# Three RMS norms of a transformer trunk, pipelined by token segments across their stage boundaries

## The edit

Three norms are changed: the one before the first feed-forward ("gla"), the one between the layers ("ffn0") and the one before the second feed-forward ("swa"). The last slab of the stage ahead is computed by token segments: both output chunks of the first segment, then each output chunk of the second. The segments are context and latent for the first two norms, and the two halves of the latent tokens for the third. The residual, squares, sum, square root and reciprocal are done for each segment by itself. The sums over partitions are spread at once by two matmuls of an all-ones 128x128 matrix (one with the running sum, one with the last squares), so that the root and the reciprocal run on the spread row; the column sums and the diagonal are gone. The first slab of the next stage also goes by segments. The weight split of the slab after it is done among the second segment's chunks, and the first two units of each feed-forward are peeled from their loops. For the third norm the normed activations and the feed-forward's intermediate lie at other places of the memory. The final norm keeps its old form.

```diff
+    def edge_ps(b0, ch, p, sg):
+        if p == 0:
+            return bank(b0, 256 * (1 - ch), 256)
+        return bank(b0 + 1 + ch, 0, sg[1] - sg[0])
+    def sum_ps(p, sg):
+        return bank(6, 256, 256) if p == 0 else bank(7, 0, sg[1] - sg[0])
...
+        def edge_slab(n, stage, rhs, parts, kc=8, turns=None):
+            s, b0, e = n % 2, slab_banks(n), EDGE[stage]
+            pe.wait_ge(wlo_ok, n + 1)
+            pe.wait_ge(out_free[s], n // 2)
+            for p, chs in ((0, (0, 1)), (1, (0,)), (1, (1,))):
+                for k in range(kc):
+                    if p == 0 and k == 2 and turns is not None:
+                        unit_turn(turns)
+                    if p == 1 and chs == (0,) and k == 3:
+                        sum_spread(stage, 0, parts[0])
+                    x_hi, x_lo = rhs(k)
+                    for ch in chs:
+                        blk = slice(ch * P, (ch + 1) * P)
+                        for j, (w, r) in enumerate(((w_hi, x_hi), (w_hi, x_lo), (w_lo, x_hi))):
+                            last = mm(edge_ps(b0, ch, p, parts[p]), w[s][:, k, blk], r(parts[p]),
+                                      k == 0 and j == 0 and (p == 1 or ch == 0), k == kc - 1 and j == 2, skip=p == 0)
+                last.then_inc(slab_done if chs == (1,) else ed_done, 1)
+        def first_slab(n, stage, l, parts, turns=None):
+            s, b0 = n % 2, slab_banks(n)
+            pe.wait_ge(wlo_ok, n + 1)
+            pe.wait_ge(out_free[s], n // 2)
+            for p, sg in enumerate(parts):
+                for k in range(DC):
+                    if p == 0 and k == 4:
+                        sum_spread(stage, 1, parts[1])
+                    if p == 1 and k == 2 and turns is not None:
+                        unit_turn(turns)
+                    pe.wait_ge(h_ok, H_BASE[l] + 8 * p + k + 1)
+                    for ch in range(2):
+                        blk = slice(ch * P, (ch + 1) * P)
+                        o = seg(b0, ch, sg) if sg in (CTX, LAT) else bank(b0 + 1 + ch, 256 * p, 256)
+                        for j, (w, r) in enumerate(((w_hi, 0), (w_hi, 1), (w_lo, 0))):
+                            last = mm(o, w[s][:, k, blk], h_of(l, r, k, sg),
+                                      k == 0 and j == 0 and not (sg == CTX and ch == 1), k == DC - 1 and j == 2,
+                                      skip=sg != LAT)
+            last.then_inc(slab_done, 1)
+        def sum_spread(stage, p, sg):
+            e = EDGE[stage]
+            pe.wait_ge(ae_ok, 2 * e + p + 1)
+            mm(sum_ps(p, sg), ones[:, :], ssq[:, sg[0]:sg[1]], True, False, skip=True)
+            pe.wait_ge(qe_ok, 4 * e + 2 * p + 2)
+            mm(sum_ps(p, sg), ones[:, :], sq[1][:, sg[0]:sg[1]], False, True, skip=True).then_inc(be_done, 1)
...
-        def norm(tiles):
-            m = stats_no[0]
-            stats_no[0] += 1
-            statistics(m, tiles)
-            spread(m, tiles, lambda a, b: dgl[:, a:b, :])
...
-        pe.wait_ge(mod_ok, F0 + 1)
-        norm(range(TILES))
-        ffn(0, F0, BOTH, 2)
-        norm(range(TILES))
-        slab(KV0, 0, h_in, BOTH, k_wait=h_wait(2, 2))
+        ffn(0, F0, BOTH)
+        first_slab(KV0, "ffn0", 2, BOTH)
         for n in range(Q0, Q0 + 4):
...
                 pe.wait_ge(ex_ok, NS)
                 pe.wait_ge(pa_ok, NS)
                 pe.wait_ge(so_ok, 8)
-            slab(n, 0, so_in, (LAT,))
-        norm(range(2, TILES))
-        ffn(1, F1, (LAT,), 1)
+            if n < F1 - 1:
+                slab(n, 0, so_in, (LAT,))
+        edge_slab(F1 - 1, "swa", so_in, (LAT_A, LAT_B))
+        ffn(1, F1, (LAT,))
...
+        def edge_square(stage, p, ch, sg):
+            e = EDGE[stage]
+            act.wait_ge(xe_ok, 4 * e + 2 * p + ch + 1)
+            act.wait_ge(sum_ok, X_BASE[stage] + 5 + ch)
+            act.activation(sq[ch][:, sg[0]:sg[1]], xT[:, 6 + ch, sg[0]:sg[1]], ACT.Square).then_inc(qe_ok, 1)
+        def edge_std(stage, p, sg):
+            e = EDGE[stage]
+            act.wait_ge(be_done, 2 * e + p + 1)
+            if p == 0 and e > 0:
+                act.wait_ge(h_ok, H_BASE[e + 1])
+            act.activation(rs_bc[:, sg[0]:sg[1]], sum_ps(p, sg), ACT.Sqrt, bias=eps_t[:, 0:1], scale=1.0 / D)\
+               .then_inc(ve_ok, 1)
+        def edge_modulate(l, p, sg, sh, chs):
+            for ch in chs:
+                act.wait_ge(t_ok, H_BASE[l] + 8 * p + ch + 1)
+                act.activation(h_of(l, 0, ch, sg), tmp[ch % 2][:, sg[0]:sg[1]], ACT.Identity,
+                               bias=mods[:, sh + ch, int(sg == CTX):int(sg == CTX) + 1]).then_inc(hh_ok, 1)
+        def edge(stage, l, parts, sh, late, row=None):
+            for ch in range(2):
+                edge_square(stage, 0, ch, parts[0])
+            edge_std(stage, 0, parts[0])
+            edge_modulate(l, 0, parts[0], sh, range(4))
+            edge_square(stage, 1, 0, parts[1])
+            edge_modulate(l, 0, parts[0], sh, range(4, DC))
+            edge_square(stage, 1, 1, parts[1])
+            edge_std(stage, 1, parts[1])
+            if row is not None:
+                unit_row(row)
+            edge_modulate(l, 1, parts[1], sh, range(4))
+            split(late)
+            edge_modulate(l, 1, parts[1], sh, range(4, DC))
...
+        def edge(n, stage, l, parts, gate, sc, nw, sh, late):
+            e, s, b0 = EDGE[stage], n % 2, slab_banks(n)
+            def residual_in(p, ch):
+                sg = parts[p]
+                c_ = int(sg == CTX)
+                dve.scalar_tensor_tensor(xT[:, 6 + ch, sg[0]:sg[1]], edge_ps(b0, ch, p, sg),
+                                         mods[:, gate + 6 + ch, c_:c_ + 1], xT[:, 6 + ch, sg[0]:sg[1]],
+                                         ALU.mult, ALU.add).then_inc(xe_ok, 1)
+            def add_square(p):
+                sg = parts[p]
+                dve.wait_ge(qe_ok, 4 * e + 2 * p + 1)
+                dve.wait_ge(sum_ok, X_BASE[stage] + 6)
+                dve.tensor_tensor(ssq[:, sg[0]:sg[1]], ssq[:, sg[0]:sg[1]], sq[0][:, sg[0]:sg[1]], ALU.add)\
+                   .then_inc(ae_ok, 1)
+            def inverse(p):
+                sg = parts[p]
+                dve.wait_ge(ve_ok, 2 * e + p + 1)
+                dve.reciprocal(rs_bc[:, sg[0]:sg[1]], rs_bc[:, sg[0]:sg[1]]).then_inc(re_ok, 1)
+                dve.wait_ge(re_ok, 2 * e + p + 1)
+            def scaled(p, ch):
+                sg = parts[p]
+                c_ = int(sg == CTX)
+                if ch >= 2:
+                    dve.wait_ge(h_ok, H_BASE[l] + 8 * p + ch - 1)
+                dve.scalar_tensor_tensor(tmp[ch % 2][:, sg[0]:sg[1]], xT[:, ch, sg[0]:sg[1]], amul[:, ch, c_:c_ + 1],
+                                         rs_bc[:, sg[0]:sg[1]], ALU.mult, ALU.mult).then_inc(t_ok, 1)
+            def low(p, ch):
+                sg = parts[p]
+                c_ = int(sg == CTX)
+                dve.wait_ge(hh_ok, H_BASE[l] + 8 * p + ch + 1)
+                dve.scalar_tensor_tensor(h_of(l, 1, ch, sg), tmp[ch % 2][:, sg[0]:sg[1]],
+                                         mods[:, sh + ch, c_:c_ + 1], h_of(l, 0, ch, sg).bitcast(F32),
+                                         ALU.add, ALU.subtract).then_inc(h_ok, 1)
             dve.scalar_tensor_tensor(amul[:, :, :], mods[:, sc:sc + 8, :], 1.0, v3(vec[:, nw:nw + 8], 2),
                                      ALU.add, ALU.mult).then_inc(amul_ok, 1)
-            if l > 0:
-                diagonal(m, dgl[:, 0 if len(segs) == 2 else 2:TILES, :], 0 if len(segs) == 2 else 2)
+            dve.wait_ge(ed_done, 2 * e + 1)
+            residual_in(0, 0)
+            residual_in(0, 1)
+            add_square(0)
+            dve.wait_ge(amul_ok, l + 1)
+            inverse(0)
+            scaled(0, 0)
+            for ch in range(DC):
+                if ch + 1 < DC:
+                    scaled(0, ch + 1)
+                low(0, ch)
+                if ch == 3:
+                    dve.wait_ge(ed_done, 2 * e + 2)
+                    residual_in(1, 0)
+            add_square(1)
+            dve.wait_ge(slab_done, n + 1)
+            residual_in(1, 1)
+            dve.wait_ge(xe_ok, 4 * e + 4)
+            dve.sem_inc(out_free[s], 1)
+            inverse(1)
+            scaled(1, 0)
+            for ch in range(DC):
+                if ch + 1 < DC:
+                    scaled(1, ch + 1)
+                low(1, ch)
+                if ch == 4:
+                    split(late)
...
+        edge(F0 - 1, "gla", 1, BOTH, 16, 32, V_NFFN, 24, F0 + 1)
+        store_unit(F0 - 1)
...
+        edge(KV0 - 1, "ffn0", 2, BOTH, 40, 48 + 8, V_NMIX + 8, 48, Q0)
...
+        edge(F1 - 1, "swa", 3, (LAT_A, LAT_B), 48 + 16, 48 + 32, V_NFFN + 8, 48 + 24, F1 + 1)
...
```

More of the change, by code:

```diff
@@ L90, in trunk @@
     so_lo = at("so_lo", H + DC * ROW, [P, DC, LX], F32R)
-    y_fin = at("y_fin", H, [P, DC, LX])
+    a_hi1 = at("a_hi1", H, [P, DC, LX], F32R)
+    a_lo1 = at("a_lo1", H + DC * LX * 4, [P, DC, LX], F32R)
     W = H + 2 * DC * ROW
@@ L110, in trunk @@
```

(149 more changed lines are left out.)

## The computation

```python
def rmsnorm(x, w):
    y = xf * lax.rsqrt(jnp.mean(xf * xf, axis=-1, keepdims=True) + EPS)
    return (y * w.astype(f32)).astype(x.dtype)
...
    for i in range(DEPTH):
        hx = rmsnorm(x, norm_mix[i]) * (1.0 + sc1) + sh1
        hc = rmsnorm(ctx, norm_mix[i]) * (1.0 + csc1) + csh1
...
        x = x + g1 * ox
        x = x + g2 * swiglu(rmsnorm(x, norm_ffn[i]) * (1.0 + sc2) + sh2, ffn_w_in[i], ffn_w_out[i])
        if not last:
            ctx = ctx + cg1 * oc
            ctx = ctx + cg2 * swiglu(rmsnorm(ctx, norm_ffn[i]) * (1.0 + csc2) + csh2,
                                     ffn_w_in[i], ffn_w_out[i])
    return rmsnorm(x, norm_final)
```

## Where the time went without the edit

| what | before |
|---|---|
| time, median of 3 runs | 1876.13 us (1873.39 to 1876.15) |
| span of the profiled execution | 1869.7 us |
| TensorE matmul busy | 1764.4 us (94%) |
| VectorE busy | 746.7 us (40%) |
| ScalarE busy | 595.4 us (32%) |
| mean granted TensorE clock | 0.962 |
| chain that ended last, TensorE's share | 87% |

### Its profile

One profiled execution on the slowest core, in us unless ns is written; L12 is line 12 of the kernel. 1 busy time (PEld: TensorE's weight loads), 2 busy tenths in 40 slices (PEclk: granted clock), 3 DMA queues, 4 the chain that ended last, 5 costly groups with the idle time before them and its releaser, 6 DMA issues.

```text
span 1869.7 us, 24186 instructions
## 1 busy us (share of the span) xinstructions
PE 1764.4 (94%) x9962; PEld 1424.9 (76%) x9962; DVE 746.7 (40%) x1065; ACT 595.4 (32%) x849; POOL 98.6 (5%) x98
## 2 busy tenths in 40 slices
PE   6999988898989999999999998969999899999998
PEld 3789866676868888888888886756655688888886
DVE  4512356655453222222222235665554543333334
ACT  3320324532233221122211123775553343122223
POOL 0000000000000000000000000014342000000003
PEclk8899988898989999999999998979999899999999
DMA  9142211101233433434241211210000223233322
GB/s 314 57 131 91 91 46 46 45 1 46 90 91 92 134 105 120 120 105 131 93 135 54 59 63 62 68 45 1 1 1 1 90 80 100 90 91 112 90 84 96
DMA packets 195287, 152.90 MB, mean 82 GB/s; under 512 B 6078, under 2 KB 193642, under 8 KB 195210
## 3 DMA queue, kind: packets, MB, share of 16 engines
q1 hardware_dynamic: 195210, 151.82, 26.7%
HBM read 149.71 MB, written 2.10 MB: 81 GB/s over the span
## 4 chain that ended last, share of the span: by engine, by line
PE 87%; DVE 6%; ACT 4%; SPq 2%; issue 1%; DMA 1%; DVEq 0%; ACTq 0%
PE ps L457 84%; PE ps L854 2%; SPq L348 1%; DVE tmp L1390 1%; ACT q_sw L1132 1%; DMA w_raw<-in_gla_w_in 1%; DVE tmp L1278 1%; DVE tmp L1387 0%; DVE h_lo L1287 0%; DVE xT L1305 0%; DVE w_lo L1237 0%; ACT tmp L1011 0%; DVE ssq L1249 0%; ACT tmp L1015 0%; ACT tmp L1067 0%
## 5 line engine op out<-in xcount | busy, mean ns | idle before, releaser
L457 PE MATMUL ps<-h_hi,w_hi 128*128 128x512 f32 (+1 forms) x1408 | 427.5, 362 | 19.7 <-DVE h_lo L1287 11.7
L457 PE MATMUL ps<-h_hi,w_lo 128*128 128x512 f32 (+1 forms) x1408 | 420.0, 356 | 0.0
L457 PE MATMUL ps<-h_lo,w_hi 128*128 128x512 f32 (+1 forms) x1408 | 419.4, 356 | 0.0
L1237 DVE TENSOR_TENSOR w_lo<-w_raw,w_hi 128x2048 fp32r<-128x2048 f32 (+1 forms) x93 | 208.8, 2245 | 424.1 <-ACT w_hi L926 424.0
L457 PEld LDWEIGHTS ps<-h_hi,w_hi 128*128 128x128 f32 x1408 | 264.7, 191 | 75.5 <-issue 29.7
L926 ACT ACTIVATE w_hi<-w_raw 128x2048 fp32r<-128x2048 f32 (+1 forms) x93 | 174.7, 1879 | 438.3 <-DMA w_raw<-in_ffn_w_in 226.4
L457 PEld LDWEIGHTS ps<-h_lo,w_hi 128*128 128x128 f32 x1408 | 268.5, 191 | 38.0
L457 PEld LDWEIGHTS ps<-h_hi,w_lo 128*128 128x128 f32 x1408 | 268.2, 190 | 38.4
L457 PE MATMUL ps<-a_hi,w_hi 128*128 128x512 f32 (+1 forms) x528 | 160.3, 358 | 0.1
L457 PE MATMUL ps<-a_hi,w_lo 128*128 128x512 f32 (+1 forms) x528 | 158.5, 355 | 0.0
L457 PE MATMUL ps<-a_lo,w_hi 128*128 128x512 f32 (+1 forms) x528 | 157.9, 354 | 0.0
(11 more groups left out here) (206 smaller groups left out, 2045.3 us busy)
## 6 DMA issues: line engine op xcount, KB each, us to landing
w_raw<-in_ffn_w_in SPq DMA_DIRECT2D x88, 512.0 KB, 5.1
ada_w<-in_w_ada SPq DMA_DIRECT2D x41, 1024.0 KB, 5.3
w_raw<-in_ffn_w_out SPq DMA_DIRECT2D x32, 512.0 KB, 5.8
w_raw<-in_gla_w_in SPq DMA_DIRECT2D x24, 512.0 KB, 7.1
ada_pre<-in_w_ada SPq DMA_DIRECT2D x7, 1024.0 KB, 12.4
w_raw<-in_ffn_w_out SPq DMA_DIRECT2D x16, 384.0 KB, 3.5
w_raw<-in_swa_w_qkv SPq DMA_DIRECT2D x10, 512.0 KB, 4.4
w_raw<-in_gla_w_o SPq DMA_DIRECT2D x8, 512.0 KB, 6.7
```

The lines of the kernel that those rows point to most:

```text
L457: return pe.matmul(o, w, r, start=start, stop=stop, skip_group_check=skip)
L1237: dve.tensor_tensor(w_lo[s][:, 0:kc, :], w_raw[s][:, 0:kc, :], w_hi[s][:, 0:kc, :].bitcast(F32), ALU.subtract).then_inc(wlo_ok, 1)
```

## Forecast, written ahead of the run

TensorE was taken as the limit, idle at three boundaries for want of a norm. Their cost of about 44 us would become 38, net 6 to 7 us faster: 1869 us, range 1860 to 1878.

## Timing with the edit

The kernel needs nearly the same time, 0.43% more.

The kernel became slower: the median of five runs is 1882.37 us (1880.16 to 1884.08) against 1873.41 us for the kernel before, also five runs. The ratio is 1.0043 with a 95% interval of 1.003 to 1.0056, or about 8 us. The forecast was 1869 us.

The account below looks back on a forecast made before the run.

Parts of the forecast that it names:

- The change hides the first token segment's norm behind the second segment's matmuls: At the three boundaries, the first segment's norm runs under the second segment's matmuls; the second norm stays half exposed.
- New stalls: TensorE following VectorE at the three boundaries, counted as new stalls of 7, 11 and 13 us.
- Savings in TensorE's busy time: At the boundaries, old statistics and spread (about 13 us) and half-clock matmuls (some 6) give way to 7 us of spread matmuls.
- the matmuls at half clock behind the norm: Later matmuls at half clock, some 6 us of the old cost of the three boundaries.
- The forecast's strongest way to the other side: Stalls halve the clock again at each boundary (some 7 us), reciprocal half longer (some 5): about 1881 us; slower: 0.12.
- The reciprocal of a whole row: New cost on the norm's chain on VectorE: estimated 1.6 us for 256 columns and 3.0 for 512.
- The third boundary as the weakest: Its halves of 256 columns give little cover: loses about 2 us, while the first gains about 5 and the second 3.

## Review

### Why the prediction was wrong

The main cause of the slower kernel is the order of work on ScalarE and VectorE at the boundary. The split of the next stage's first weight slab waits for weights that land late, and it stands ahead of the segmented residual and squares. So TensorE waited 6.13, 4.67 and 4.69 us before the first spread (the matmuls against ones that sum the first segment's squares over the partitions). With that split alone moved behind the first squares the kernel took 1874.61 us, equal to the kernel before (ratio 1.0004), where the change as made took 1882.37 us (ratio 1.0043).

- **"The change hides the first token segment's norm behind the second segment's matmuls": this step failed.** It took VectorE to be free when the first segment's products end. It was not: at the first boundary ScalarE waited 7.61 us for the weights by DMA and VectorE 8.38 us for ScalarE. The trace of the kernel before already shows it: there the split ended at 531.0 us and the slab at about 534.6, too late for a residual a third of the way into the slab. The forecast counted no wait at the first spread; the trace has 15.5 us.
- **New stalls, forecast at 31 us in all: the sum was near by luck, its parts were wrong.** TensorE was idle for 32.2 us at the boundaries. But 15.5 us of that was the unforeseen wait, and the later waits, the ones that were forecast, came to 16.7 us. With the split moved the idle time was 23.8 us, so the forecast of the later waits was too high by about 7 us even there.
- **Savings in TensorE's busy time, forecast at about 12 us: this term failed by the most.** The forecast put the matmuls at half clock behind the norm (some 6 us by its count) at nothing and the spread matmuls at 7 us, where the old statistics and spread took 13. Measured, the statistics and spread matmuls went from 13.2 to only 12.4 us, and the half-clock loss (busy time times the missing share of the clock, at the three boundaries) from 12.5 to 13.6 us. Over the three stretches of the run that hold the boundaries, TensorE's busy time grew by 2.1 us. With the split moved and the reciprocals left out it was still only 2.3 us below the kernel before. During each of its seven longer pauses at the boundaries (2.0 to 6.1 us), or right behind it, the granted clock fell to its lower level (1.2 of 2.4 GHz) and stayed there for 3 to 7 us, so the new spreads and chunks also ran at half clock. The Trainium skill tells of this pattern in "TensorE: Matmul & The Clock Gate", section "HAM oscillation — how this bites in real kernels": where each short burst of matmuls is followed by a wait for a transfer, each next burst starts at the lower clock. This trace agrees, here with waits for a norm: a stretch at half clock came with each of the seven.
- **The forecast's strongest way to the other side, 1881 us, came near the measured time in part by luck.** It had the return of the lower clock right. Its other half, a reciprocal half as long again as estimated, did not happen, and the wait at the first spread was not in it.
- **The reciprocal of a whole row, estimated at 1.6 and 3.0 us from two short ones: right in kind, a little low.** It took 1.75 and 3.35 us, 13.7 us of VectorE in all. With a constant in its place alone, a kernel that leaves the reciprocal out, the time was 1878.16 us, still slower than before; with the constant and the split moved it was 1860.89 us (ratio 0.9928). So the reciprocal is the second cost: it ate the gain that was left once the split was out of the way.
- **The third boundary as the weakest: right in direction, too small.** It was put at a loss of 2 us and lost 7.1, while the first two, put at gains of 5 and 3 us, lost 1.7 and 2.2. With the third norm alone in its old form the kernel took 1876.04 us (ratio 1.0009), and the stretch around it came back to within 0.7 us of before. Moving the split does not cure it: with the split moved the stretches around the first two norms were 3.1 and 0.5 us shorter than before, but the third was 3.8 us longer, and even with the reciprocals left out as well it was no shorter (0.9 us longer). So where the split was moved, the gain at the first boundary and the loss at the third cancelled. That halves of 256 columns give TensorE too little work to hide the chain is a likely reason, which no run shows by itself.

What stays open: the kernel with the constant and the old split had a median some 2.7 us above its profiled execution, and the reciprocals' share by whole times (4.2 us with the split in front, 13.7 us without) differs more than by the boundary stretches (10.6 and 11.4 us). The scatter goes with the clock: in that kernel's two slowest executions (1880 and 1882 us) the mean granted clock was 0.958 and 0.959, in its three fastest (1872 to 1876 us) 0.965 and 0.966; where in the kernel this lies is not shown. The split moved together with the third norm in its old form was not run; by the stretches it would be some 3 us faster than before, an estimate. The second weight split, which stands among the second segment's chunks, was not tried apart.

### What to carry to other kernels

When a dependent step is moved earlier in time, look at what stands ahead of it in the program order of its engine: an operation that used to end just before the old moment, because it waits for a transfer, now holds the new one. Read from the trace of the kernel before when that operation ends, and move it too. Spreading a few numbers over all partitions ahead of a slow elementwise operation lengthens that operation, here from 0.19 us for 6 columns to 1.75 us for 256; count it per column of the row that it will run on. And look at each place of a change by itself: here, once the order was right, the first place gained, the second stayed level and the third still lost.

### What the runs showed of the hardware

- The reciprocal on VectorE costs (3353 - 1754) / 256 = 6.25 ns per column, from its times for 512 and 256 columns. That is about six times the 1.04 ns of a scaled product, (752 - 485) / 256 from the same two lengths in the changed kernel's trace. The Trainium skill, "VectorE: DVE Perf Modes", section "First, the fixed hardware budget", says that the reciprocal is an iterative divide with a repeat count of 8. Taken as eight passes of 1.04 ns that would be 8.3 ns, an estimate; the measurement is lower, and it decides.
- With the split moved and the constant in place of the reciprocals, the first boundary showed no loss of clock at all: its longest pauses were 0.72 and 1.87 us, and the granted clock stayed at 1.00 (2.4 GHz). With the split moved alone, the same boundary had pauses of 1.84 and 3.18 us. The clock fell to 0.50 within about 1 us after each, and 3.4 us were lost at half clock. So the length of one pause does not tell by itself whether the clock falls: a pause of 1.87 us had no fall behind it in one run, one of 1.84 us had one in the other.
